# Extra products of a matrix of ones on TensorE between the out-projection and the first expert item

### What is the reference?

```python
h = h + mixed @ w_out[l]
h = h + moe(rms_norm(h, g_ffn[l]), w_router[l], b_router[l], w_gu[l], b_gu[l], w_down[l], b_down[l])

def moe(...):
    logits = xf @ w_router + b_router
    top_logit, top_e = lax.top_k(logits, TOP_K)          # 4 of 32
    gates = jax.nn.softmax(top_logit, axis=-1)
    ...                                                  # tokens sorted by expert into blocks
    def expert_block(args):
        xb, e = args
        hid = clamped_swiglu(xb @ w_gu[e] + b_gu[e])
        return hid @ w_down[e] + b_down[e]
```

### What does the change do?

A helper issues n products of a 128x128 float32 matrix of ones with itself into the first 128 columns of a PSUM bank (bank 7, or bank 0 in the last place). It waits for nothing and signals nothing, and no engine reads what it writes. It is called in five places: 6 products before the last tile's transposes, 3 before its router product, 14 after that, 5 before the first sum of token numbers, and 20 after it. That makes 48.

```diff
                         else:
                             router(i - 1)
+            def warm(n, at=7):
+
+                for _ in range(n):
+                    pe.matmul(banks[at][:, 0:P], ones[:, :], ones[:, :], start=True, stop=True)
+
+            warm(6)
             turn_row_tile(NT - 1)
+            warm(3)
             router(NT - 1)
+            warm(14)
 
             pe.wait_ge(mask_ready, 1)
             pe.wait_ge(slots_ready, 1)
@@
+            warm(5)
             sum_ids(0)
+            warm(20, 0)
             pe.wait_ge(idx_copied, 1)
             pe.wait_ge(xs_in, 16)
             turn(xs, xs_turned)
```

### What did one profiled run look like?

One profiled execution on the slowest core, in us unless ns is written; L12 is line 12 of the kernel. 1 busy time (PEld: TensorE's weight loads), 2 busy tenths in 40 slices (PEclk: granted clock), 3 DMA queues, 4 the chain that ended last, 5 costly groups with the idle time before them and its releaser, 6 DMA issues.

```text
span 1563.9 us, 21029 instructions
## 1 busy us (share of the span) xinstructions
PE 1489.4 (95%) x6895; PEld 1021.2 (65%) x6895; DVE 1234.1 (79%) x1144; ACT 1002.6 (64%) x806; POOL 374.5 (24%) x306
## 2 busy tenths in 40 slices
PE   6989999995899999999999999999999999999995
PEld 5866654354566766666667666666666676766663
DVE  4333554235799999999999999999999999999985
ACT  4233444232577777777777777777777777777763
POOL 3002222000232222222233322222223332222221
PEclk9989999996899999999999999999999999999996
DMA  8200102407799999999999999999999999999954
GB/s 294 95 14 2 54 0 108 187 36 260 260 358 374 361 387 375 363 374 375 358 383 369 349 380 362 386 362 376 365 376 359 379 373 350 385 358 396 362 181 142
DMA packets 92841, 454.70 MB, mean 291 GB/s; under 512 B 11342, under 2 KB 11712, under 8 KB 60048
## 3 DMA queue, kind: packets, MB, share of 16 engines
q1 hardware_dynamic: 84288, 432.34, 72.3%
q0 software_dynamic: 8528, 22.04, 6.4%
HBM read 438.93 MB, written 20.12 MB: 294 GB/s over the span
## 4 chain that ended last, share of the span: by engine, by line
PE 79%; DVE 2%; ACT 1%; DMA 1%; issue 0%; POOL 0%; DVEq 0%; ACTq 0%; POOLq 0%
PE bank L671 69%; PE bank L634 4%; PE bank L665 3%; PE bank L686 1%; PE bank L623 0%; PE bank L538 0%; DMA sum_rows<-misc,row_idx 0%; PE bank L659 0%; PE bank L564 0%; DVE ring L1374 0%; PE bank L613 0%; PE bank L583 0%; DVE res L1368 0%; DMA ring<-sum_rows 0%; PE bank L569 0%
## 5 line engine op out<-in xcount | busy, mean ns | idle before, releaser
L671 PE MATMUL bank<-parts 128*96 128x512 f32 x3072 | 995.2, 398 | 5.2 <-DVE low L1151 3.1
L1151 DVE TENSOR_TENSOR low<-ring,parts 128x2048 fp32r<-128x2048 f32 x384 | 870.3, 2287 | 73.5 <-ACT parts L870 73.5
L870 ACT ACTIVATE parts<-ring 128x2048 fp32r<-128x2048 f32 x384 | 738.3, 1924 | 275.4 <-PE bank L671 275.2
L671 PEld LDWEIGHTS bank<-parts 128*96 128x96 f32 x3072 | 499.5, 163 | 227.4 <-issue 15.1
L671 PE MATMUL bank<-low,parts 128*96 128x512 f32 x1536 | 609.7, 397 | 0.0
L671 PEld LDWEIGHTS bank<-low,parts 128*96 128x96 f32 x1536 | 249.7, 163 | 99.6
L1472 POOL DMA_INDIRECT misc<-ffn_rows,tok_idx x32 | 79.8, 2492 | 649.9 <-DVE tok_idx L1241 649.9
L527 PE MATMUL bank<-parts 128*128 128x512 f32 (+4 forms) x888 | 155.4, 336 | 5.5 <-DVE parts L998 2.8
L527 PEld LDWEIGHTS bank<-parts 128*128 128x128 f32 (+1 forms) x888 | 132.8, 197 | 31.1 <-issue 7.4
L1495 POOL DMA_INDIRECT gate_rows_sb<-gate_rows,gate_idx x32 | 88.0, 2750 | 25.0 <-POOL gate_idx L1492 25.0
L998 DVE TENSOR_TENSOR parts<-ring,parts 128x512 fp32r<-128x512 f32 x40 | 29.5, 737 | 71.2 <-ACT parts L774 71.2
(11 more groups left out here) (200 smaller groups left out, 869.9 us busy)
## 6 DMA issues: line engine op xcount, KB each, us to landing
ring<-in_w_gu_dram SPq DMA_DIRECT2D x256, 1024.0 KB, 7.5
ring<-in_w_down_dram SPq DMA_DIRECT2D x128, 1024.0 KB, 7.1
ring<-in_w_in_dram SPq DMA_DIRECT2D x6, 2048.0 KB, 8.8
ring<-in_w_out_dram SPq DMA_DIRECT2D x1, 4096.0 KB, 12.8
res<-in_x_dram SPq DMA_DIRECT2D x4, 512.0 KB, 5.5
sum_rows<-misc SPq DMA_DIRECT2D x4, 512.0 KB, 11.8
ffn_rows<-ring SPq DMA_DIRECT2D x4, 512.0 KB, 2.8
ring<-sum_rows SPq DMA_DIRECT2D x4, 512.0 KB, 5.0
```

What stands on the lines that cost most here:

```text
L671: mm = pe.matmul(out_bank[0:SLOTS, :], lhs[:, x_half, k, :], w[:, q * 512:(q + 1) * 512], start=(start and n == 0), stop=(stop and n == 2))
L870: act.activation(stage[:, g % STAGES, :, :], src, ACT.Copy).then_inc(hi_done, step_of(it, g))
L1151: v.tensor_tensor(dst, src, stage[:, g % STAGES, :, :].bitcast(F32), ALU.subtract).then_inc(lo_done, step_of(it, g))
```

### How fast was the old version?

| | before |
|---|---|
| median of 3 runs | 1564.96 us (1563.56 to 1565.74) |
| profiled execution, its own time | 1565.68 us |
| span of the profile | 1563.9 us |
| TensorE busy with products | 1489.4 us, 95% |
| VectorE busy | 1234.1 us, 79% |
| ScalarE busy | 1002.6 us, 64% |
| granted TensorE clock, mean | 0.977 of full speed |
| chain that ended last, share of the line of the expert products | 69% |

### Did it help?

New time over old: 0.9981, so close to no change.

| | before | after |
|---|---|---|
| median | 1563.99 us (22 runs, 1560.11 to 1566.30) | 1560.89 us (22 runs, 1557.52 to 1563.09) |
| ratio | | 0.9981, 95% interval 0.9975 to 0.9988 |
| profiled execution, its own time | 1565.68 us | 1558.23 us |
| span of the profile | 1563.9 us | 1556.5 us |
| TensorE busy | 1489.4 us | 1492.7 us |

The change saves 3.1 us by the medians, 0.2% (1 - 0.9981 is 0.19%). The two spans differ by 7.4 us, which is far more, so the first task is to find out how much of that belongs to the change.

A forecast was written before the change was run, and what follows sets the result against it. A chain of small dependent steps from last router product to first expert item was taken to bound the kernel, TensorE's part at half clock. Terms summed to 5.9 us, less half a microsecond, giving 1559.6 us, range 1557.2 to 1563.2 us.

The forecast's parts named there:

- faster by over 0.2%: Outcome for the whole kernel: a gain of over 0.2%, given a chance of 0.74.
- within 0.2%: Outcome for the whole kernel: a time within 0.2% of the kernel before, given a chance of 0.21.
- The router product at full clock: Last router product: falls from 3.62 to 1.87 us, a gain of 1.75 us.
- The products lie off the path as long as the clock is high: Gaps of TensorE: added products fit at 0.24 us each, 20 taking 4.8 us in the 6.16 us ahead of the first turn.
- the half microsecond that the prediction took off: Allowance taken off the forecast gain for added products that run into a wait: half a microsecond.
- The first turn: Ahead of the first item: the turn falls from 1.51 to 0.82 us, the time of the second, gaining 0.7 us.
- The first item: First item, 376.0 to 382.3 us at half clock: does the same work in half of that, gaining 3.15 us.
- the weak spot: Last hole, between the end of the ones and the first item: a clock fall there leaves some 2.5 us, about 1562.5 us.
- The loop's start: Hole between first item and loop: the clock's fall is not touched; its fall and rise may move about a microsecond either way.
- The position and token-number products: These products of TensorE, without the half clock, give about 0.3 us.
- The slower kernel of 1570 us: Clock falls despite the products: 0.48 us each, 20 take 9.6 us in 6.16 us, the 14 overrun too; slower had chance 0.05.

The follow-up runs named there:

- the hole filled: The changed kernel with 27 instead of 20 products ahead of the first turn and 8 more between it and the first item's products: 1558.29 us, ratio 0.9971.

### Why was the prediction right in direction and too high in size?

**What the gain is.** The changed kernel is 3.1 us faster because of 9 of its 48 products of ones, 6 ahead of the last tile's transposes and 3 behind them. They keep the granted clock at 1.00 through the last router product, which then takes 1.97 us instead of 3.62 us. That is 1.65 us of the gain, and behind it the clock also comes back sooner in the first item and at the loop's start, which is worth 1.4 us more. With these 9 alone the kernel took 1560.17 us, ratio 0.9982 to the kernel before, interval 0.9972 to 0.9993; with the 39 others alone it took 1563.34 us, ratio 0.9995, interval 0.9985 to 1.0005. The whole change had 0.9981 (0.9975 to 0.9988) first and 0.9990 (0.9980 to 0.9999) on the chip of these runs. The traces separate the kernels more sharply. Counted from the start of the last tile's transposes, the work up to the loop's first sum of token numbers takes 63.24 us in the mean of three traces of before, 60.38 us in two of after, 60.26 us with the 9 alone, and 63.42 us with the 39 alone. No run separates the 6 from the 3.

**The prediction's range and direction held, partly by luck.** It gave 1559.6 us and a range of 1557.2 to 1563.2 us; 1560.89 us lies in it. But it started from 1564.96 us, the median of 3 runs, and the median of 22 runs is 1563.99 us, so 1 us of the way came from the starting point. The forecast gain was 5.4 us and the measured one is 3.1 us. At 0.2% it lies on the border between "faster by over 0.2%", the outcome held most likely, and "within 0.2%". The terms must be looked at one by one.

**The router product at full clock: right.** 1.75 us were forecast, and its end came 1.65 us sooner.

**The products lie off the path as long as the clock is high: this step failed for the 14 behind the router product.** The prediction's sum let the clock stay high once products filled the gaps. It did not: it fell at about 353.7 us, when the router product had just ended. The 14 products therefore ran mostly at half clock and took 5.00 us. VectorE had the input of the position products (with which TensorE counts the tokens' positions) ready at about 357.4 us, as this row of the timeline of after shows, and they started at 357.90 us, behind the last of the 14:

```profile
357.21 0.23 DVE L1216 CAST onehot<-ring 128x128 bf16<-128x128 f32 x1
```

Without the 14 the position products started 8.50 us after the start of the transposes, with them 8.91 us: 0.41 us lost, near the half microsecond that the prediction took off.

**The first turn, TensorE's transposes of the first item's token rows: 0.7 us forecast, 0.28 us gained up to the first item's bias products.** The turn itself fell from 1.51 to 0.85 us. But behind it stands a step of VectorE that also has routing work of its own to finish, in program order. In the timeline of after:

```profile
367.51 0.81 ACT L908 ACTIVATE parts<-bank 128x768 fp32r<-128x768 f32 x1 [12.31 <-PE bank L673]
...
368.77 0.14 DVE L1284 TENSOR_SCALAR trips<-ring 1x1 int32<-1x1 f32 x1
368.84 0.94 DVE L1309 TENSOR_TENSOR parts<-bank,parts 128x768 fp32r<-128x768 f32 x1
```

ScalarE's half is done at 368.32 us, and VectorE starts the other half at 368.84 us, behind its own instructions. In this place the turn was no longer what came last. In before the same order of instructions cost 0.13 us (ScalarE's half done at 374.80 us, the other half started at 374.93 us), here it cost 0.52 us.

**The first item: 3.15 us forecast for a full clock, 0.94 us gained, the main miss.** The prediction's sum counts the clock as high through the first item. It named the weak spot itself, the hole around the first turn, and said that with a fall there only some 2.5 us would be left, but it forecast the case without the fall. The fall came, at 367.4 us, and 3.1 us were left. The clock came back 4.3 us into the first item, where before it came back after 6.2 to 6.3 us: 2 us less at half clock, worth 1 us. It is shown that the fall cost most of the rest. With 7 more products ahead of the turn and 8 behind it the clock stayed at 1.00, and the time from the bias products to the loop's first main product went from 35.05 to 33.16 us (35.99 us in before). That is 2.83 us less than in before and not 3.15 us; where the last 0.3 us went no run shows. The late products had no part in the 0.94 us, since the 9 early ones alone gave the same 35.05 us.

That the clock comes back sooner with the 9 early products is measured, and it does not follow the first item. Counted from the start of the last tile's transposes, it came back after 28.4 to 28.7 us in the four traces without these 9 (three of before, one with the 39 others alone), and after 25.1 to 25.2 us in three with them (two of after, one with the 9 alone). With the 39 late products alone the first item began 1.3 us later than in before, and the clock came back at nearly the same moment (28.4 us). Why the moments lie where they do is left open.

**The loop's start: "about a microsecond either way" forecast, 0.48 us gained.** From the loop's first main product to its first sum of token numbers the traces show 4.88 us before, 4.40 us after, and 5.21 us with the hole filled. Here too the moment at which the clock comes back does not follow the work: it is 62.6 to 62.9 us after the start of the transposes in the traces without the 9 early products, and 59.3 us in those with them, also with the hole filled. With the hole filled the loop's first main product came 1.87 us sooner than in after and the clock no sooner, so 0.81 us of the gain went.

**The sum.** 1.65 - 0.41 + 0.28 + 0.94 + 0.48 is 2.94 us. The way from the first sum of token numbers to the first turn took 0.13 us longer, which is less than the 0.2 us by which it differs among the three traces of before. The position and token-number products took 0.04 us less, where 0.3 us were forecast. That makes 2.85 us. It lasts to the end, as forecast: the executions' time from the start of the transposes on is 1212.1 us before and 1209.2 us after.

**The rivals.** The slower kernel of 1570 us, in which the clock is low all through and the products overrun their gaps, did not come. With the 9 early products left out the first part of it did, though not the slower kernel (1563.34 us): the router product ran at half clock, the 14 took 6.06 us in a gap of 4.26 us, and the routing came 1.45 us later. By "TensorE: Matmul & The Clock Gate" of the Trainium skill, section "What's actually happening", the clock has two levels, half rate is the default, activity releases it, and the transition moves from run to run. The two levels are what the windows here show (0.50 and 1.00). The shift from run to run is seen ahead of the changed stretch (0.87 and 0.96 between 80 and 120 us); inside the stretch three traces of before agree within 0.1 us.

### What carries over to other kernels?

Filling TensorE's gaps paid where the clock would otherwise have fallen just ahead of a TensorE step that nothing hides: here 9 products, about 2.4 us of engine time in gaps of 2.14 and 1.17 us, saved 3 us, and 39 more, behind that step, saved nothing. Read the clock window by window after such a change, product group by product group: a group that itself runs mostly at half clock takes nearly twice the time and can overrun its gap (14 products took 6.06 us in a gap of 4.26 us). If the forecast names a place where the clock may fall, add up that case too: here it is the one that came. And before two traces are compared, look at a point ahead of the change: here the spans of the first two differ by 7.4 us, and 4.66 us of that were there already.

### What did the runs show of the hardware?

The clock fell behind a stretch in which TensorE was not idle for long. In after, its products covered 1.50 us of the window from 350 to 352 us and all of the one from 352 to 354 us, the largest part of it the 1.97 us of router products of 32 columns; the clock fell at about 353.7 us, and the next window stands at 0.50. So a TensorE that the profile shows as busy did not mean that the clock would hold.

A product of ones (two instructions with their weight loads) took about 0.24 us at full clock, 4.71 us for 20, and 0.43 us where most of them ran at half clock, 6.06 us for 14.

The moments at which the clock changes repeated from trace to trace when they are counted from the start of the last tile's transposes. In three traces of before, whose starts differ by up to 1.95 us, it came back after 28.6 to 28.7 us, and in the two of the changed kernel after 25.2 us. Work that started sooner or later in between did not move them: at the loop's start the clock came back after 59.3 us both in after and with the hole filled, though the loop's first main product stood at 55.98 us in the one and at 54.11 us in the other.
